# Two block kernel with PEER experts: fewer gate batches in the first eight steps of the dense loop, and the second gathered tile's choice from the ninth step on

**Profile.** How to read it: one execution, slowest core, us unless ns; L and a number is a source line. 1 busy time by engine, 2 the same in 40 slices (tenths; PEclk the granted TensorE clock), 3 DMA queues, 4 the chain that set the end, 5 groups by cost and what they waited for, 6 DMA issues and landing times. The chain is left out here.

```text
span 3348.4 us, 46062 instructions
## 1 busy us (share of the span) xinstructions
PE 3096.9 (92%) x16440; PEld 2061.0 (62%) x16440; DVE 2462.3 (74%) x5627; ACT 1311.1 (39%) x3317; POOL 1342.1 (40%) x1040
## 2 busy tenths in 40 slices
PE   7999899789999998989699999997899999999887
PEld 2466488656666666655344554786666666666553
DVE  5874369979799788877721253599888898788777
ACT  3232122476556555500101162224675565555100
POOL 0000000536566677767300000005356567667765
PEclk9999999899999999999899989998899999999999
DMA  8510262869999999999812101527789999999998
GB/s 293 186 51 26 95 226 70 302 221 391 387 372 400 409 398 409 409 409 409 340 56 82 59 11 38 201 70 269 249 341 392 368 399 408 396 409 409 409 409 346
DMA packets 282683, 931.23 MB, mean 278 GB/s; under 512 B 31804, under 2 KB 32460, under 8 KB 281944
## 3 DMA queue, kind: packets, MB, share of 16 engines
q0 software_dynamic: 147840, 536.96, 41.1%
q1 hardware_dynamic: 134616, 391.34, 31.1%
HBM read 921.87 MB, written 6.32 MB: 277 GB/s over the span
## 5 line engine op out<-in xcount | busy, mean ns | idle before, releaser
L739 PE MATMUL psum<-hT,mod 128*128 128x256 f32 x4096 | 983.0, 395 | 56.5 <-ACT big L1197 52.7
L739 PEld LDWEIGHTS psum<-hT,mod 128*128 128x128 f32 x4096 | 791.7, 198 | 182.4 <-issue 76.1
L1207 ACT ACTIVATE levels<-key_numbers,hT 128x128 bf16<-128x128 f32 x1712 | 541.7, 388 | 318.2 <-PE psum L775 318.2
L1860 DVE SCALAR_TENSOR_TENSOR tmp<-w,small,tmp 128x1024 f32<-128x1024 f32 x339 | 435.8, 1285 | 68.1 <-DMA w<-in_peer_up,tmp 32.9
L2035 POOL DMA_INDIRECT w<-in_peer_u,tmp x172 | 237.3, 1380 | 595.0 <-DVEq L1688 457.8
L1840 DVE CUSTOM_DVE_ANT_0 w<-w,hn 128x1024 f32<-128x1024 f32 x342 | 408.8, 1224 | 70.2 <-DMA w<-in_peer_u,tmp 36.6
L2035 POOL DMA_INDIRECT big<-in_peer_down,tmp x86 | 116.1, 1350 | 722.3 <-DVEq L1688 645.2
L749 PE MATMUL psum<-rows,big 128*128 128x512 f32 x768 | 345.4, 593 | 4.1 <-DVE big L1793 4.1
L775 PEld LDWEIGHTS psum<-x,levels 128*128 128x128 bf16 x6144 | 226.7, 101 | 187.6 <-issue 133.2
L775 PE MATMUL psum<-x,levels 128*128 128x32 bf16 x6144 | 238.3, 196 | 70.3 <-issue 30.8
L1223 ACT ACTIVATE small<-small 128x4 f32<-128x4 f32 x128 | 26.3, 205 | 641.3 <-DVE small L1840 641.2
(11 more groups left out here) (324 smaller groups left out, 4278.7 us busy)
## 6 DMA issues: line engine op xcount, KB each, us to landing
mod<-in_uT SPq DMA_DIRECT2D x256, 512.0 KB, 6.8
rows<-in_peer_v SPq DMA_DIRECT2D x64, 512.0 KB, 6.8
rows<-in_peer_up SPq DMA_DIRECT2D x64, 512.0 KB, 6.8
w<-in_w_in SPq DMA_DIRECT2D x14, 2048.0 KB, 8.3
srow<-in_peer_v SPq DMA_DIRECT2D x32, 512.0 KB
tmp<-in_peer_v SPq DMA_DIRECT2D x32, 512.0 KB
srow<-in_peer_up SPq DMA_DIRECT2D x32, 512.0 KB
tmp<-in_peer_up SPq DMA_DIRECT2D x32, 512.0 KB
```

What stands on the lines that cost most here:

```text
L739: last = nc.tensor.matmul(ps[4 + e % 2][:, 0:ND], ub[e % UV][:, k, :], hT[:, k, ND:SEQ], start=k == 0, stop=k == KC - 1)
L1207: last = nc.scalar.activation(hits[n % HITS][:, j * P:(j + 1) * P], keyno, ACT.Abs, bias=nibT[:, n * BATCH + j:n * BATCH + j + 1])
L1860: last = stt(y, row, c8[g % 2][:, b:b + 1], y, ALU.mult, ALU.add)
```

**Timings so far.**

- time, median of 3 runs: 3347.74 us (3345.48 to 3353.01)
- profiled execution: 3350.17 us, its span 3348.4 us
- TensorE matmul: 3096.9 us busy (92%)
- VectorE: 2462.3 us (74%)
- ScalarE: 1311.1 us (39%)
- GpSimd: 1342.1 us (40%)
- HBM read: 921.87 MB, 277 GB/s over the span

**Reference program.**

```python
def peer(h, w_query, sub_keys, expert_down, expert_up):
    ht = h.reshape(T, Dm)
    qry = (ht @ w_query).reshape(T, PEER_HEADS, 2, PEER_HALF_2)
    sub_scores = jnp.einsum('thpc,hpkc->thpk', qry, sub_keys)
    top_s, top_i = lax.top_k(sub_scores, K)                      # K = 16, of 128 keys
    cand_s = top_s[:, :, 0, :, None] + top_s[:, :, 1, None, :]
    cand_id = top_i[:, :, 0, :, None] * N_KEYS + top_i[:, :, 1, None, :]
    best_s, best_c = lax.top_k(cand_s.reshape(T, PEER_HEADS, K * K), K)
    expert_id = jnp.take_along_axis(cand_id.reshape(T, PEER_HEADS, K * K), best_c, axis=-1)
    gate = jax.nn.softmax(best_s, axis=-1)
    def block(args):                                             # 128 experts a token, of 16384
        u = expert_down[ib]
        act = jax.nn.gelu(jnp.einsum('pd,ped->pe', xb, u), approximate=False) * gb
        return jnp.einsum('pe,ped->pd', act, expert_up[ib])
```

**Change tried.** Three schedule functions are changed. `EARLY - AHEAD` is 8. The batches due in the first eight steps grow by one a step in place of two or three, and by 2.6 a step after that until they meet the old line. The old line is `2 * e + 8` from step 8 on, so the two meet at step 23 or 24. The copies are held to the batches that are done. The pieces of tile 1's choice begin at step 8 with one a step, in place of five in six steps from step 1 on; the last one falls in step 48 in place of 49. `spreads_due` and `unit_table` (so the units due in each step) are computed from these functions and move with them.

```diff
@@ -103,7 +103,10 @@
 
 def batches_due(e):
 
-    return 0 if e < 0 else min(LATER, 2 * e + 4 + min(4, e // 2))
+    short = EARLY - AHEAD
+    if e < short:
+        return 0 if e < 0 else 4 + e
+    return min(LATER, 2 * e + 8, 4 + short + (e - short + 1) * 13 // 5)
 
 
 def spreads_due(e):
@@ -113,7 +116,7 @@
 
 def copies_due(e):
 
-    return 0 if e < 0 else min(LATER // 4, (e + 1) // 2 + 1)
+    return 0 if e < 0 else min(LATER // 4, (e + 1) // 2 + 1, batches_due(e + 1) // 4)
 
 
 def blocks_before(n):
@@ -123,7 +126,7 @@
 
 def pieces_due(e):
 
-    return min(PIECES, (e + 1) * 5 // 6)
+    return max(0, min(PIECES, e + 1 - (EARLY - AHEAD)))
 
 
 def first_units(n):
```

**Forecast.** ScalarE was taken to bound the short steps and DMA the later part. Saving 10 to 12 us less 4.5 us for moved batches gave 6 to 8 us a layer, 14 in both: 3334 us, range 3322 to 3349.

**Effect.** Run time went up by 0.63%.

The changed kernel takes 3370.91 us (median of 4 runs, 3367.58 to 3378.82) against 3349.69 us before: the ratio is 1.0063, with a 95% interval of 1.0046 to 1.0081. It is 21 us slower, where 14 us faster was forecast. The span of its profiled execution is 3377.0 us.

The account below looks back on a forecast made before the run.

Parts of the forecast that it names:

- ScalarE bounds the short steps, and ten batches fewer free it: Eight short steps of each layer: 18 us less on ScalarE, so the stretch takes 36 to 38 us, 10 to 12 shorter.
- The sum for TensorE: Next limit in the short steps: eight second products of about 3.7 us and 12 batches of 0.47 us make 35 us.
- The moved batches cost 4.5 us a layer where TensorE is full: After the short steps: the nine or ten moved batches cost 10 x 0.47 = 4.5 us on a full TensorE.
- ScalarE there has room: Where the moved batches run and TensorE is full: ScalarE is busy only 123.64 of 203 us.
- VectorE and the late pieces: After the short steps: VectorE has 32 us idle up to step 48, room for the moved pieces.
- The strongest other way named in the forecast: Steps 8 to 48: late pieces and rows delay VectorE and gathers, DMA-bound end loses the gain: 3357 us; slower given 0.10.
- The DMA-bound later part keeps what the early part gives: Later part, DMA share 1.02 from 1170 to 1420 us: begins earlier with the same bytes left and keeps the gain.

**Why the prediction was wrong.**

**The main cause.** The change also sets the copies of gates out of PSUM by the batches due in the next step: they are not held to the batches that TensorE has done, as the text on the change says. In steps 8 to 23 of each layer eight copies then stand in ScalarE's order ahead of the GELU that TensorE needs, but wait for batches that TensorE makes only in that next step. Take step 8: 14 batches are due by it and 17 by step 9, so the rule asks for the fourth copy in step 8, though that copy needs 16 batches. The kernel before had made 24 batches due by step 8, and none of its copies from step 8 on came ahead of its batches. ScalarE, which works ahead of TensorE, must stand still until TensorE has come to the batches at the end of step 9, then makes the copy (1.07 us) and the GELU (about 0.4), and TensorE, whose first product two blocks on goes into the PSUM bank that this GELU reads, waits for that. By the schedule functions it happens in steps 8, 10, 11, 13, 14, 16, 17 and 19: eight times, and the trace has eight waits of TensorE on the GELU, 8.3 us in all. Two products behind the 1.45 us waits took 5.38 us in place of 3.70, another 3.4 us at a lower clock. And a step with a wait was longer by 0.15 us more than the wait: 9.01 us from the second product at 805.92 to that at 814.93, with a wait of 0.74, against 8.12 from 825.94 to 834.06 with none, both with three batches; eight times that is 1.2 us. The three make the 12.9 us that a layer lost to it. With the copies held to the batches of the step itself, and nothing else changed in any engine's work, the kernel took 3348.74 us in place of 3370.91 (ratios to before of 0.9991 and 1.0063), and steps 8 to 24 took 127.6 us in place of 140.5 in both layers.

**ScalarE bounds the short steps, and ten batches fewer free it: right, but the term was too big.** The forecast was 48 us down to 36 to 38. Measured were 41.6 and 41.5, from 48.1 and 47.0, so the gain was 5.5 to 6.6 us and not 10 to 12. The sum for TensorE held eight second products and twelve batches, 35 us (the schedule has eleven batches there). It left out the first product that stands ahead of step 8's second one, about 3.5 us, and the start: step 0 still has four batches, TensorE waits for their hits, and then its clock is down, so that steps 0 and 1 took 14.6 us where the six behind them took 23.4, 3.9 each. In the changed kernel the start reads, from TensorE's timeline in the first layer:

```profile
717.37 0.55 PE L778 MATMUL psum<-x,levels 128*128 128x32 bf16 x12 [0.32 <-ACT levels L1213]
719.20 0.55 PE L778 MATMUL psum<-x,levels 128*128 128x32 bf16 x12 [1.28 <-ACT levels L1213]
721.04 0.55 PE L778 MATMUL psum<-x,levels 128*128 128x32 bf16 x12 [1.28 <-ACT levels L1213]
721.42 6.07 PE L752 MATMUL psum<-rows,x 128*128 128x512 f32 x8
727.34 0.55 PE L778 MATMUL psum<-x,levels 128*128 128x32 bf16 x12
727.72 3.68 PE L752 MATMUL psum<-srow,x 128*128 128x512 f32 x8
```

And the two stretches, steps 0 and 1 and the six behind them:

```profile
713.00:727.70 14.70, 11.81 (x78) 5.95 (x77) 14.39 (x25) 14.20 (x40) 7.79 (x7) 0.77 0.65 205
727.70:751.10 23.40, 23.40 (x127) 11.37 (x123) 15.69 (x26) 12.80 (x36) 12.27 (x10) 1.00 0.96 357
```

In the first ScalarE is busy 14.20 of 14.70 us and the granted clock is 0.77 in the mean, between the levels of 1.2 and 2.4 GHz; in the second TensorE is full at 1.00. The waits (2.88 us) and the slow product (6.07 us for 3.68) cost 5.3 us; the kernel before has them too. Against that, the 35 us had priced the other work too high, at 4.2 us for a second product and a batch (3.7 and 0.47), where they took 3.9.

**The moved batches cost 4.5 us a layer where TensorE is full: right in kind, and a little too high.** Without the stalls steps 8 to 24 took 127.6 us against 124.1 before, 3.5 us more: nine batches of 0.39 us, the 8.12 us of a step with three batches less the 7.73 of one with two. Both sizes together: without the stalls the new batches led by 6.3 us in both layers together at step 24, where 12 to 16 were forecast.

**"ScalarE there has room": the step that failed.** It was read from busy time, 123.64 of 203 us. ScalarE had the time, but one wait put ahead of a needed GELU in its order is enough: the page's group of copies shows 165.4 us of idle time before them in place of 63.5. The forecast priced the batches and gave the copies' new places no cost; they cost 12.9 us a layer. The Trainium skill, in Perfetto Trace Analysis, section Tensor Engine Instruction (MATMUL, LD_WEIGHTS), states that ScalarE takes its instructions strictly first in, first out. The trace agrees: the copy stood waiting 5.79 us, and the GELU of the block ran only behind it.

**VectorE and the late pieces: no cause of the loss.** With the new schedule of pieces alone, put into the kernel before, the ratio was 1.0008 (0.9999 to 1.0018). The strongest other way named in the forecast, late pieces and a DMA-bound end, gave 3357 us; the time lay above that, and by another mechanism.

**The DMA-bound later part keeps what the early part gives: right in the main, and it kept the loss as well.** At step 48 the two layers were 10.2 and 11.3 us behind, at step 127 13.5 and 10.7, with a DMA share of 1.03 from 1170 to 1420 us as before (1.02). With the copies held to the batches of the step itself and the old pieces, the lead in both layers together was 6.3 us at step 24 and 5.9 at step 127, and the kernel 5.6 us faster (ratio 0.9985, interval 0.9975 to 0.9994). With the new pieces kept and only the copies put right, 6.3 us at step 24 were 3.6 at step 127, and the medians are 3348.74 against 3352.89 us, which can't be told from no change. So even without the stall the 14 us that were forecast were not there.

**What to carry to other kernels.**

When a schedule is a set of counts due by each step, write down for every item which engine's step it needs and compare it with the step that it is placed in: an item that waits for the other engine's next step, put ahead of something that the other engine needs, can stall both, here by up to 1.45 us a time, the length of the item and its follower. Idle share of an engine doesn't say that work can be moved on it; look at what stands behind the moved wait. And when two counts are kept in a ratio (four batches, one copy), slow both in the same step: a limit taken from the next step's count places the one ahead of the other.

**What the runs showed of the hardware.**

TensorE's granted clock fell behind short waits. In steps 8 to 24 of the changed kernel waits of 0.69 to 1.12 us left the next first product at 3.69 us. Where a wait of 0.73 or 0.74 us in one step was followed by one of 1.45 us in the next, the next product took 5.38 us. This happened twice in each layer, at the same steps. The granted clock was 1.00 in 818 to 821 us, which holds the 1.45 us wait, 0.71 in the next 2 us and 0.63 in the 3 us behind them, so part of the product ran at the level of 1.2 GHz, and it was back at 1.00 from 826 us on. A wait of 1.45 us thus cost 3.1 us. The waits were seen and the clock was seen; that the pair of waits, rather than the longer one alone, brings the clock down was not tried.
